# Prompt attention: the next head's compressed step behind the sixth query tile's selected step

**Profiler page.** One profiled execution on the slowest core, in us unless ns is written; L12 is line 12 of the kernel. 1 busy time (PEld: TensorE's weight loads), 2 busy tenths in 40 slices (PEclk: granted clock), 3 DMA queues, 4 the chain that ended last, 5 costly groups with the idle time before them and its releaser, 6 DMA issues. The chain is left out here.

```text
span 4072.6 us, 54759 instructions
## 1 busy us (share of the span) xinstructions
PE 3807.9 (94%) x20290; PEld 2932.6 (72%) x20290; DVE 1807.0 (44%) x2980; ACT 944.1 (23%) x2138; POOL 1216.5 (30%) x1021
## 2 busy tenths in 40 slices
PE   8999989998799999999999998989989999999999
PEld 5666666666576888878877766666657688888887
DVE  4555456554443111126662216666555411112666
ACT  3333333333210000000000005655531100000001
POOL 0211112110132333324341105656533233332432
PEclk9999999999699999999999999999989999999999
DMA  4010101101041111123331220000033111111322
GB/s 148 29 41 26 37 27 38 41 26 37 24 123 65 41 41 41 41 83 102 90 124 34 70 77 30 2 2 1 2 94 93 65 41 41 41 41 50 121 86 80
DMA packets 321874, 223.99 MB, mean 55 GB/s; under 512 B 28427, under 2 KB 313220, under 8 KB 319812
## 3 DMA queue, kind: packets, MB, share of 16 engines
q1 hardware_dynamic: 316020, 214.98, 17.8%
q0 software_dynamic: 2048, 5.25, 0.5%
q10 hardware_dynamic: 3650, 1.64, 0.2%
HBM read 191.54 MB, written 34.37 MB: 55 GB/s over the span
## 5 line engine op out<-in xcount | busy, mean ns | idle before, releaser
L773 PE MATMUL ps<-xT,work 128*128 128x272 f32 x2688 | 643.4, 392 | 0.0
L773 PEld LDWEIGHTS ps<-xT,work 128*128 128x128 f32 x2688 | 510.7, 190 | 105.3
L1304 PE MATMUL ps<-xn,work 128*128 128x363 f32 (+1 forms) x1536 | 549.8, 477 | 6.8 <-issue 6.7
L773 PE MATMUL ps<-xn,work 128*128 128x272 f32 x2016 | 489.9, 392 | 3.9 <-DVE work L844 3.9
L773 PEld LDWEIGHTS ps<-xn,work 128*128 128x128 f32 x2016 | 382.9, 190 | 83.9 <-issue 5.1
L387 PE MATMUL ps<-work 128*128 128x272 f32 x1676 | 400.8, 395 | 17.8 <-PEq L1143 7.8
L387 PEld LDWEIGHTS ps<-work 128*128 128x128 f32 x1676 | 318.7, 191 | 89.7 <-issue 22.8
L2928 POOL TENSOR_SCALAR work<-work 128x640 f32<-128x640 f32 (+4 forms) x192 | 313.6, 1643 | 197.1 <-DVE work L2831 196.8
L1304 PEld LDWEIGHTS ps<-xn,work 128*128 128x128 f32 x1536 | 261.6, 192 | 103.3 <-issue 19.3
L646 POOL TENSOR_TENSOR xT<-xT,work 128x272 f32<-128x272 f32 x96 | 198.4, 2079 | 264.2 <-DVE work L512 165.4
L2014 POOL TENSOR_TENSOR xT<-xT,consts 128x512 f32<-128x512 f32 x96 | 133.7, 1405 | 454.6 <-DVEq L1844 386.2
(11 more groups left out here) (425 smaller groups left out, 5855.7 us busy)
## 6 DMA issues: line engine op xcount, KB each, us to landing
work<-in_ffn_w_in_dram SPq DMA_DIRECT2D x88, 512.0 KB, 5.0
xn<-in_ffn_w_out_dram SPq DMA_DIRECT2D x46, 704.0 KB, 4.5
work<-in_gdn_w_in_dram SPq DMA_DIRECT2D x32, 512.0 KB, 4.2
work<-in_ffn_w_out_dram SPq DMA_DIRECT2D x18, 704.0 KB, 4.5
ffn_parked_residual<-xT SPq DMA_DIRECT2D x2, 4352.0 KB, 13.7
work<-in_gdn_w_out_dram SPq DMA_DIRECT2D x32, 256.0 KB, 2.9
work<-in_nsa_w_out_dram SPq DMA_DIRECT2D x64, 128.0 KB, 2.8
xT<-ffn_parked_residual SPq DMA_DIRECT2D x4, 1632.0 KB, 10.2
```

The costliest lines, as they stand in the source:

```text
L773: ins = pe.matmul(acc(a, n), w[:, k, :], t[:, k, a * SUB:(a + 1) * SUB], start=(first and k == 0), stop=(k == HK - 1), skip_group_check=True)
L1304: mm = pe.matmul(unit_acc(u, m), w[j % 2][:, k, :], c.xn[:, k, o:o + cnt], start=(k == 0), stop=(k == KD - 1))
```

**Starting point.**

| | before |
|---|---|
| median of 3 runs | 4073.18 us (4071.87 to 4073.95) |
| profiled execution, its own time | 4074.25 us |
| its span in the profile | 4072.6 us |
| TensorE busy in the span | 3807.9 us (94%) |
| VectorE / ScalarE / GpSimd busy | 1807.0 / 944.1 / 1216.5 us |
| prompt attention's transposes, first to last | 2450.3 to 2984.5 us |
| 2550 to 2900 us: TensorE busy | 44.45 to 46.22 us of each 50 |
| 2550 to 2900 us: VectorE busy | 30.20 to 32.68 us of each 50 |

**Computes.**

```python
# per block of 128 queries; qg: queries of 2 groups x 8 heads, 64 wide
s_c = einsum('bqghd,bngd->bghqn', qg, kc)          # compressed: 63 block keys
p_c = masked_softmax(s_c, m_c)
o_c = einsum('bghqn,bngd->bqghd', p_c, vc)
...
s_s = einsum('bqghd,bgqkd->bghqk', qg, ks)         # selected: causal keys
p_s = masked_softmax(s_s, m_s)
o_s = einsum('bghqk,bgqkd->bqghd', p_s, vs)
...
s_w = einsum('bqghd,bkgd->bghqk', qg, k_win)       # window: last 512 keys
p_w = masked_softmax(s_w, m_w)
o_w = einsum('bghqk,bkgd->bqghd', p_w, v_win)
o = g[..., 0:1] * o_c + g[..., 1:2] * o_s + g[..., 2:3] * o_w
```

**Patch.** One number in the list's construction: the compressed step of head t + 1 is placed between the selected and the window step of tile 5 (the sixth) in place of tile 2 (the third). Buffers, PSUM banks and waits follow from the list.

```diff
     for t in range(HG):
         for i in range(QT):
             steps.append((t, "s", i))
-            if i == 2 and t + 1 < HG:
+            if i == 5 and t + 1 < HG:
                 steps.append((t + 1, "c", None))
             steps.append((t, "w", i))
     NK = len(steps)
```

**After the run.** The edit hardly moved the run time (+0.13%).

| | before | after |
|---|---|---|
| median of 20 runs each | 4073.47 us (4067.74 to 4077.03) | 4078.27 us (4071.85 to 4081.89) |
| profiled execution, its own time | 4074.25 us | 4078.78 us |
| its span in the profile | 4072.6 us | 4077.1 us |
| TensorE busy in the span | 3807.9 us | 3813.2 us |
| first to last scores of the attention stage | 527.80 us | 531.78 us |

The ratio after to before is 1.0013, 95% interval 1.0007 to 1.0019: slower by 0.13%, a small loss. Each of the two profiles is of one execution. The last line of the table is from the start of the first head's first selected scores to the start of the last head's last window scores (L2730); of the 4.5 us between the two spans, 4.0 lie there.

A forecast was written before the change was run, and what follows sets the result against it. No engine was taken as full; a step lasts the longer of TensorE's work and the loop through VectorE and ScalarE. 7 x (5.25 - 6.1) = -6 us gave 4067 us, between 4056 and 4078 us 8 times in 10.

The forecast's parts named there:

- What removing the step from the third tile saves: Third selected step's mask to fifth tile's scores: 4.90 or 6.38 us less by head, mean 6.1 us saved.
- The dearer form: Third tile's stretch at 17.43 us, costing 6.38 us, with matmuls at half TensorE's clock after idle time; four of five heads.
- What the step costs in the sixth tile: Compressed step between the sixth tile's two steps: about 4.9 us loop, 0.15 bias matmuls, 0.2 larger products; about 5.25 us.
- The forecast loop: Sixth tile: both PSUM banks held, window scores wait for compressed maxima; 4.74 us to VectorE's last subtraction, about 4.9 with mask.
- VectorE's 2 us of coefficients: Sixth tile's window step: coefficient work on VectorE might hold up its maxima and copies by 0.5 us.
- The term of the sum for what comes behind the moved step: Later steps of the sixth tile and the seventh's: bound by their own loop, unchanged in length, compressed transposes fitting their slack.
- its way to the other side: Sixth window step: 0.5 us VectorE delay, idle time halving TensorE's clock, 1.4 us per head; 7 x 1.05 us slower, 4081 us.

The follow-up runs named there:

- the four profiles: Profiles of the kernels before and after, each as it is and with 7 filler matmuls a head in its idle time: stage 527.80, 531.78, 520.21, 522.31 us.

**Why the prediction was wrong.**

The forecast was 4067 us, a gain of 6 us; the kernel became slower, from 4073.47 to 4078.27 us, by 0.13% (0.07% to 0.19%).

The main cause of the measured loss is TensorE's clock, 2.4 us of it by the four profiles; the place itself adds 2.0. Behind the compressed step in its new place TensorE idles 1.08 and 0.84 us in the eighth tile's selected step, and in six heads of seven the matmuls of the following step then run partly at the lower of its two clock levels (1.2 GHz, granted at 0.50) and make that step's iteration 1.63 us longer, 9.8 us in all. The third tile's place had such a loss too, but 1.48 us in five heads, 7.4 in all. Without the clock, the step and its waits take 5.19 us in the sixth tile and 4.90 in the third, 0.29 us a head more, 2.0 in all. Together that is 4.4 us; the attention stage, first to last scores, grew by 4.0, as the first head's first steps, at the lower clock in both profiles, happened to take some 0.5 us less. This is shown by filling the two idle times with matmuls whose result nobody reads: with 7 of them per head no head lost the clock behind the idle time, the changed kernel's stage fell from 531.78 to 522.31 us and the earlier kernel's from 527.80 to 520.21 us, and the whole kernels were at 0.9991 (0.9981 to 1.0000) and 0.9987 (0.9978 to 0.9996) of the kernel before. The same kind of filler where TensorE was not idle, 13 per head, made the changed kernel take 4096.76 us.

Point by point:

- What removing the step from the third tile saves, forecast at 6.1 us a head: nearly right. The stretch that took 15.95 or 17.43 us takes 11.06 us. The dearer form stood in five heads of seven, not in the share of four in five that was read, so the mean is 5.96 us, of which 1.06 are clock.
- What the step costs in the sixth tile, forecast at 5.25 us: the step and its waits cost 5.19 us. The sixth tile's selected and window scores lie 9.92 us apart in place of 4.73. The forecast loop is there: the window step's mask waits 0.50 us for VectorE's last compressed subtraction, because that tile's steps hold both PSUM banks.
- VectorE's 2 us of coefficients, feared to hold up the window step: they did not; that iteration takes 4.12 us as before.
- The term of the sum for what comes behind the moved step: this is the step that failed. The forecast said that "the later steps of that tile and of the seventh are bound by their own loop and stay as long as they are", put the eighth tile at nothing without a word, and so had no loss of clock in the sum; 9.8 us were measured. The steps that it named kept their lengths, and so did the eighth tile's selected step, 5.88 us, bound by its loop. But that step falls four places behind the compressed one, which has no products, so the products that used to fill its wait (1.53 us) are gone from it: TensorE idles 1.08 and 0.84 us where it idled 0.65. An idle time that costs nothing in its own iteration made the next one slower: 6.07 in place of 4.44 us, in six heads. The sum credited the removal with the third tile's loss of clock and charged the new place with none. The forecast had named a loss of clock, 1.4 us a head, only in its way to the other side, at 4081 us, as a result of idle time in the sixth tile's window step and together with a VectorE delay that did not come; the size is near the 1.63 us measured, the place and the reason are not. With the measured terms, 7 x (5.19 - 5.96) + 9.8 gives +4.4 us in place of -6.

Why the place itself costs 2.0 us more over seven heads was not tried alone; the trace has the mask's wait of 0.50 us there, and the step in the third tile overlaps with steps of one bank each.

The Trainium skill, in "TensorE: Matmul & The Clock Gate", section "Loop structure matters more than you think", puts it so: "Whether your matmuls stay warm is determined by your loop nest". The trace agrees for six of seven heads: the 8 score matmuls of the eighth tile's window step take 1.35 us with the list of the kernel before, and 1.91 to 2.50 us with the changed list, which leaves 1.08 and 0.84 us idle in front of them; in the seventh head they took 1.35 us. The section "What's actually happening" of the same page of the Trainium skill lists two clock states, 1.2 and 2.4 GHz. The trace agrees: the 0.50 granted from 2637.30 to 2640.50 us is the lower one.

**What to carry to other kernels.**

When a step moves in a software pipeline, so do the holes it leaves in later iterations (here: no products, four steps on); go through each of those iterations for TensorE's idle time, even where another engine's loop sets their length. A small hole can be harmless: in the kernel before, 0.80 and 0.49 us of idle time in the fifth tile's selected step cost no clock in any head, while 1.08 and 0.84 us in the changed kernel did in six of seven. If the old place shows matmuls at the lower clock, count that loss on both sides of the sum or on neither. A few matmuls of no use in such an idle time, cut to fit (7 per head, 4065.96 beside 4070.25 us), can pay for themselves; a few too many (13) undo the gain.

**What the runs showed of the hardware that was not expected.**

In the six heads of the changed kernel that lost the clock, it did not fall during the idle time but after it: in one of them it was granted at 1.00 up to 2636.50 us, through the 1.08 and 0.84 us, and at 0.50 from 2637.30 to 2640.50 us, when the matmuls had begun again. And the same idle time did not always cost it. In the first head of the kernel after, with 1.09 and 0.84 us of idle time, the scores ran at full speed (timeline, TensorE):

```profile
2500.18 0.23 PE L2720 MATMUL ps<-work 128*128 128x128 bf16 x1 [1.09 <-ACT work L2874]
...
2501.31 0.23 PE L2720 MATMUL ps<-work 128*128 128x128 bf16 x1 [0.84 <-ACT work L2874]
...
2501.52 1.35 PE L2730 MATMUL ps<-work 64*128 64x512 f32 x8
...
2505.97 0.49 PE L2730 MATMUL ps<-work 64*128 64x128 f32 x4
```

From 2501.52 to 2505.97 are 4.45 us, against 6.07 us in the six later heads. With 13 matmuls added behind these scores, two heads of seven kept the full clock behind the same idle time, and in the kernel before two of seven did behind 1.80 us. What decides between the two was not tried.
